# Retention rows transposed by DMA, and the group norm's weights folded into the output weights

**Trace summary.** The page is one execution under the profiler, slowest core; times in us unless marked ns, Lnnn a source line. Parts: engine busy times, 40 slices in busy tenths (PEclk is TensorE's granted clock), DMA queues, the critical chain, the costliest instruction groups (busy, mean ns, idle before and its releaser), DMA issues.

```text
span 819.1 us, 13957 instructions; the slowest of 8 cores (817.5 to 819.1 us)
## 1 busy us (share of the span) xinstructions
PE 791.7 (97%) x5014; PEld 427.1 (52%) x5014; DVE 368.8 (45%) x587; ACT 240.4 (29%) x452; POOL 194.8 (24%) x239
## 2 busy tenths in 40 slices
PE   3999997999999999999999999999999999999996
PEld 3885544555555555555555555555555544444442
DVE  4787576787787877622222222222222223222222
ACT  3587212445444454421111111111111111111111
POOL 5014025877755546200010100000000000000000
PEclk9999998999999999999999999999999999999998
DMA  8885957275422221146435353422111022333311
GB/s 180 179 244 130 189 81 120 73 162 158 139 105 78 79 102 54 52 111 130 76 66 89 52 102 54 83 47 44 35 27 25 1 81 103 109 123 106 124 54 64
DMA packets 24339, 78.40 MB, mean 96 GB/s; under 512 B 2816, under 2 KB 4608, under 8 KB 23504
## 3 DMA queue, kind: packets, MB, share of 16 engines
q0 software_dynamic: 8400, 27.79, 20.5%
q1 hardware_dynamic: 15648, 49.58, 19.0%
q10 hardware_dynamic: 224, 0.15, 0.1%
HBM read 85.70 MB, written 19.60 MB: 129 GB/s over the span
## 4 chain that ended last, share of the span: by engine, by line
PE 88%; DMA 3%; DVE 3%; issue 2%; POOL 1%; ACT 1%; DVEq 0%; SPq 0%; POOLq 0%; ACTq 0%
PE pb L963 19%; PE pb L967 19%; PE pb L1008 19%; PE pb L721 12%; PE pb L833 6%; PE pb L712 6%; DMA sb_X<-xp 2%; DMA sb_wd<-cwb 1%; PE pb L863 1%; PE pb L704 1%; PE pb L823 1%; PE pb L1016 1%; PE pb L770 1%; DVE sb_ht L1274 1%; DVE sb_ht L1277 1%
## 5 line engine op out<-in xcount | busy, mean ns | idle before, releaser
L1411 DVE TENSOR_TENSOR sb_ht<-pb,sb_sgate 128x422 bf16<-128x422 f32 (+1 forms) x110 | 65.9, 599 | 246.1 <-PE pb L967 246.1
L963 PE MATMUL pb<-sb_xt,sb_gu 128*128 128x422 bf16 (+1 forms) x880 | 175.5, 342 | 0.5 <-DVE sb_wd L1342 0.5
L967 PE MATMUL pb<-sb_xt,sb_gu 128*128 128x422 bf16 (+1 forms) x880 | 175.5, 342 | 0.0
L1008 PE MATMUL pb<-sb_wd,sb_ht 128*128 128x512 bf16 x704 | 152.1, 379 | 0.0
L1140 ACT ACTIVATE sb_sgate<-pb 128x422 f32<-128x422 f32 (+1 forms) x110 | 57.5, 523 | 244.9 <-PE pb L963 244.8
L967 PEld LDWEIGHTS pb<-sb_xt,sb_gu 128*128 128x128 bf16 x880 | 85.4, 97 | 72.2
L963 PEld LDWEIGHTS pb<-sb_xt,sb_gu 128*128 128x128 bf16 x880 | 85.3, 97 | 72.2 <-issue 0.7
L721 PE MATMUL pb<-sb_ht,sb_xt 128*128 128x512 bf16 (+1 forms) x528 | 122.0, 384 | 0.2
L1008 PEld LDWEIGHTS pb<-sb_wd,sb_ht 128*128 128x128 bf16 x704 | 68.9, 98 | 83.0
L712 PE MATMUL pb<-sb_xt,sb_wd 128*128 128x512 bf16 (+3 forms) x672 | 91.5, 296 | 2.2 <-DVE sb_xt L1191 2.2
L721 PEld LDWEIGHTS pb<-sb_ht,sb_xt 128*128 128x128 bf16 (+1 forms) x528 | 50.8, 99 | 56.2 <-issue 3.5
(11 more groups left out here) (123 smaller groups left out, 726.5 us busy)
## 6 DMA issues: line engine op xcount, KB each, us to landing
sb_X<-xp SPq DMA_DIRECT2D x32, 512.0 KB, 4.6
yp<-sb_X SPq DMA_DIRECT2D x32, 512.0 KB, 2.6
sb_gu<-gub POOLq DMA_DIRECT2D x22, 512.0 KB, 6.9
sb_X<-yp SPq DMA_DIRECT2D x16, 512.0 KB, 3.6
sb_wd<-wdb POOLq DMA_DIRECT2D x11, 512.0 KB, 9.1
sb_ht<-wretb POOLq DMA_DIRECT2D x4, 1024.0 KB, 23.4
sb_wd<-cwb POOLq DMA_DIRECT2D x12, 256.0 KB, 9.9
sb_wd<-srT SPq DMA_DIRECT2D x8, 256.0 KB, 3.1
```

Source lines behind the costliest of these rows:

```text
L963: ins = e.matmul(PB[bg][:, :c1 - c0], lhsT=GU[:, f % 3, kc, 0:128], rhs=XT[:, kc, c0:c1], start=(kc == 0), stop=(kc == 7))
L967: ins = e.matmul(PB[bu][:, :c1 - c0], lhsT=GU[:, f % 3, kc, 128:256], rhs=XT[:, kc, c0:c1], start=(kc == 0), stop=(kc == 7))
L1008: ins = e.matmul(PB[bk][:n, :], lhsT=HT[:, f, mcol(t):mcol(t) + n], rhs=WD[:, f, cb * 512:(cb + 1) * 512], start=(f == 0), stop=(f == NFF ...
L1411: e.tensor_tensor(out=HT[:, f, c0:c1], in0=PB[gu_banks(k)[1]][:, :c1 - c0], in1=sgate[:, k % 2, :c1 - c0], op=ALU.mult).then_inc(S["dve_ht ...
```

**Timings so far.**

- time, median of 3 runs: 821.68 us (821.61 to 822.95)
- the profiled execution's own time: 820.82 us
- its span, slowest core: 819.1 us (cores: 817.5 to 819.1)
- PE busy: 791.7 us, 97%
- DVE, ACT, POOL busy: 368.8, 240.4, 194.8 us
- mean granted TensorE clock, core shown: 0.993
- chain that ended last: PE 88%, DMA 3%, DVE 3%, issue 2%

**Computes.**

```python
# x: 2064 prompt rows (16 learned rows + 2048) and 64 sample rows per core, 1024 columns
z = rmsnorm(x, norm1_g) @ w_in                    # b, c, h, q, k, v, g: 512 columns each
conv_out = b * causal_conv3(c * h)                # 512 columns
o, S = retention(rope(q), rope(k), v, S0)         # 8 heads of 64, blocks of 128 rows
o = (o - mean(o)) * rsqrt(var(o) + 1e-5)          # within a head
o = o.reshape(N, L, 512) * ret_norm_g
ret_out = silu(g) * o
x = x + concat([conv_out, ret_out]) @ w_out       # 1024 x 1024
x = x + (silu(xn @ w_gate) * (xn @ w_up)) @ w_down  # xn = rmsnorm(x, norm2_g), 2816 wide
y = rmsnorm(x, final_norm_g)
```

**Change tried.** The rows of tile j now go from `ro` to blocks 4 to 7 of `MIXT` by one DMA transpose on SyncE's queue, ahead of the store of tile j-1's residual rows. The TensorE transposes, their eviction and the semaphores `pe_rotr` and `act_mixt` are gone. ScalarE multiplies the retention half of `WOUT` by `ret_norm_g` once, in step 2. What waited for `act_mixt` waits for the transposes' landing (`mixed_landed`), for `act_wo`, or, for the gate projection's PSUM bank, for `act_sg`.

```diff
+        def mixed_landed(w, j):
+
+            for r in range(2):
+                if (j + r) // 2:
+                    w.wait_ge("d_mx%d" % r, 16 * ((j + r) // 2))
+
         def y_stored(w, j):
 
             w.wait_ge("o_y%d" % ((L_FIN + j) % 4), 16 * (j // 4 + 1))
@@ -411,6 +417,15 @@
                 w.wait_ge("dve_xa1", j)
                 e.dma_start(out=y_rows(t), in_=X[:rows(t), (L_RES + j - 1) % 4, 0:D]).then_inc(
                     S["o_x%d" % ((L_RES + j - 1) % 4)], 16)
+
+            def mixed_rows(j):
+
+                t = ORDER[j]
+                n = rows(t)
+                w.wait_ge("dve_ro", j)
+                mixed_landed(w, j - 1)
+                e.dma_start_transpose(out=MIXT[:, 4:8, mcol(t):mcol(t) + n], in_=ro[:n, :]).then_inc(
+                    S["d_mx%d" % (j % 2)], 16)
 
             e.dma_start(out=Xm[:NMETA, 0:D], in_=meta).then_inc(S["d_xm"], 16)
             for t in range(1, 18):
@@ -442,6 +457,8 @@
             load_s0(0)
             load_s0(1)
             for i in range(3, NORD + 3):
+                if i - 2 <= NORD - 1:
+                    mixed_rows(i - 2)
                 if i >= 4:
                     store_x1(i - 3)
                 if 4 <= i < NORD - 1:
@@ -667,7 +684,7 @@
             rsqrt2(last - 1)
             rsqrt2(last)
 
-            w.wait_ge("pe_rotr", last)
+            mixed_landed(w, last)
             w.wait_ge("o_nrs0", 16 * 4)
             w.wait_ge("o_nrs1", 16 * 4)
             w.wait_ge("o_nrp", 16)
@@ -827,8 +844,8 @@
             def out_proj(j, cb):
                 t = ORDER[j]
                 n = rows(t)
-                w.wait_ge("act_mixt", j)
-                w.wait_ge("d_wout", 32)
+                mixed_landed(w, j)
+                w.wait_ge("act_wo", 1)
                 for kc in range(8):
                     ins = e.matmul(PB[cb][:n, :], lhsT=MIXT[:, kc, mcol(t):mcol(t) + n],
                                    rhs=WOUT[:, kc, cb * 512:(cb + 1) * 512], start=(kc == 0), stop=(kc == 7))
@@ -836,8 +853,8 @@
 
             def out_proj_samples():
 
-                w.wait_ge("act_mixt", SIDX)
-                w.wait_ge("d_wout", 32)
+                mixed_landed(w, SIDX)
+                w.wait_ge("act_wo", 1)
                 for kc in range(8):
                     i0 = e.matmul(PB[0][0:64, :], lhsT=MIXT[:, kc, 0:64], rhs=WOUT[:, kc, 0:512],
                                   start=(kc == 0), stop=(kc == 7))
@@ -845,14 +862,6 @@
                                   start=(kc == 0), stop=(kc == 7))
                 i0.then_inc(S["pe_wo0"], 1)
                 i1.then_inc(S["pe_wo1"], 1)
-
-            def rows_tr(j):
-                n = rows(ORDER[j])
-                w.wait_ge("dve_ro", j)
-                pr = pbf(3).rearrange("p (k n) -> p k n", k=8)
-                for hp in range(4):
-                    ins = e.transpose(out=pr[:, hp, :n], in_=ro[:n, hp * 128:(hp + 1) * 128], identity=ident[:n, :n])
-                ins.then_inc(S["pe_rotr"], 1)
 
             def norm2_tr(j):
                 n = rows(ORDER[j])
@@ -904,8 +913,6 @@
             project(3, 1, 1, "pe_k")
             scores(2)
             sample_products(0)
-            w.wait_ge("act_sg", 2)
-            rows_tr(1)
             values_and_state(2)
 
             for i in range(3, NORD):
@@ -919,7 +926,7 @@
                 w.wait_ge("dve_v", updates(i - 1))
                 w.wait_ge("dve_xt2", i - 4)
                 project(i, 2, 2, "pe_v")
-                w.wait_ge("act_mixt", i - 2)
+                w.wait_ge("act_sg", i - 1)
                 project(i, 3, 3, "pe_g")
                 queries_keys_tr(i)
                 w.wait_ge("dve_rq", i)
@@ -937,8 +944,6 @@
                     norm2_tr(i - 3)
                 if i - SIDX - 1 < 8:
                     sample_products(i - SIDX - 1)
-                w.wait_ge("act_sg", i)
-                rows_tr(i - 1)
 
 
             def gate_up(k):
@@ -957,7 +962,7 @@
                     w.wait_ge("dve_xa1", last)
                 elif k == GU_DRAIN + 2:
                     w.wait_ge("dve_xt2", last)
-                    w.wait_ge("act_mixt", last)
+                    w.wait_ge("act_sg", last)
                 w.wait_ge("dve_ht", gu_prev(k) + 1)
                 for kc in range(8):
                     ins = e.matmul(PB[bg][:, :c1 - c0], lhsT=GU[:, f % 3, kc, 0:128],
@@ -981,8 +986,6 @@
             gate_up(2)
             gate_up(3)
             norm2_tr(last - 1)
-            w.wait_ge("act_mixt", last - 1)
-            rows_tr(last)
             gate_up(4)
             w.wait_ge("dve_xa0", last - 1)
             out_proj(last, 0)
@@ -1098,16 +1101,14 @@
                 e.copy(out=Sbf[0:64, :, 0:64], in_=S32[0:64, :, :])
                 e.copy(out=Sbf[64:128, :, 64:128], in_=S32[64:128, :, :]).then_inc(S["act_Sbf"], 1)
 
-            def mixed_rows(j):
-                t = ORDER[j]
-                n = rows(t)
-                w.wait_ge("pe_rotr", j)
+            def scale_wout():
+
+                w.wait_ge("d_wout", 32)
                 w.wait_ge("dve_par", 2)
                 for hp in range(4):
-                    ins = e.activation(out=MIXT[:, 4 + hp, mcol(t):mcol(t) + n],
-                                       in_=pbf(3).rearrange("p (k n) -> p k n", k=8)[:, hp, :n], func=AF.Copy,
+                    ins = e.activation(out=WOUT[:, 4 + hp, :], in_=WOUT[:, 4 + hp, :], func=AF.Copy,
                                        scale=rng[:, hp:hp + 1])
-                ins.then_inc(S["act_mixt"], 1)
+                ins.then_inc(S["act_wo"], 1)
 
             for i in range(1, NORD):
                 n = rows(ORDER[i])
@@ -1130,8 +1131,8 @@
                              func=AF.Silu).then_inc(S["act_sg"], 1)
                 if i - 1 != SIDX:
                     state_copy(i - 1)
-                if i >= 2:
-                    mixed_rows(i - 1)
+                if i == 2:
+                    scale_wout()
 
             def silu(k):
                 (c0, c1) = FCH[GUI[k][1]]
@@ -1150,7 +1151,6 @@
             scale2(last - 1)
             silu(2)
             silu(3)
-            mixed_rows(last)
             silu(4)
             square2(last)
             silu(5)
@@ -1319,7 +1319,7 @@
                 n = rows(ORDER[j])
                 w.wait_ge("pool_gn", j)
                 w.wait_ge("pool_cg", j)
-                w.wait_ge("pe_rotr", j - 1)
+                mixed_landed(w, j - 1)
                 e.tensor_tensor(out=ro[:n, :].rearrange("p (h e) -> p h e", h=8),
                                 in0=sg[:n, j % 2, :].rearrange("p (h e) -> p h e", h=8),
                                 in1=gst[:n, j % 2, 16:24].unsqueeze(2).to_broadcast([n, 8, 64]),

```

More of the change, by code:

```diff
@@ L150 @@
     "pe_tr1", "pe_h", "pe_c", "pe_b", "pe_q", "pe_k", "pe_v", "pe_g", "pe_qtr", "pe_ktr", "pe_sc", "pe_pv", "pe_kv",
-    "pe_rotr", "pe_skv", "pe_wo0", "pe_wo1", "pe_tr2", "pe_gate", "pe_up", "pe_dn0", "pe_dn1", "pe_dz", "pe_zs",
-    "act_sq1", "act_xs1", "act_hsb", "act_cacc", "act_csq", "act_Sbf", "act_sg", "act_QK", "act_mixt",
+    "pe_skv", "pe_wo0", "pe_wo1", "pe_tr2", "pe_gate", "pe_up", "pe_dn0", "pe_dn1", "pe_dz", "pe_zs",
+    "act_sq1", "act_xs1", "act_hsb", "act_cacc", "act_csq", "act_Sbf", "act_sg", "act_QK", "act_wo",
     "act_sq2", "act_xs2", "act_silu", "act_ysq", "act_zsq",
@@ L163 @@
     "d_wret", "d_wout", "d_s0bf", "d_s00", "d_s01",
-    "d_gu0", "d_gu1", "d_gu2", "d_wd", "d_gf",
+    "d_mx0", "d_mx1", "d_gu0", "d_gu1", "d_gu2", "d_wd", "d_gf",
     "o_x0", "o_x1", "o_x2", "o_x3", "o_y0", "o_y1", "o_y2", "o_y3", "d_xz", "d_gz", "d_pairs", "o_z0", "o_z1", "o_nrs0", "o_nrs1", "o_nc", "o_nrp",
```

**Effect.** Run time went up by 0.94%.

The changed kernel takes 829.74 us (median of 5 runs) against 821.78 us: ratio 1.0094, 95% interval 1.0081 to 1.0107. It is slower by 8.0 us.

What follows compares the result with a forecast made beforehand. The prediction took TensorE to bound the pipeline over the row tiles: 821.7 - 3.7 (transposes saved) + 6.8 (stall for tile 3) = 824.8 us, range 817.6 to 833 us; faster 0.36, within 0.2% 0.12, slower 0.52.

Steps and rivals of the forecast that it cites:

- TensorE is the bound and loses 3.7 us of transposes: Pipeline over the row tiles: four transposes fewer before the next projection, 0.23 us each time, 3.7 us over 16 tiles.
- In step 2 nothing is gained: Step 2 of the pipeline: the four transposes hide in a wait for VectorE, so removing them saves nothing there.
- ScalarE's four passes over the output weights lie in a gap: ScalarE gains four passes over the output weights in a gap and loses 1.1 us a step that no one waited for.
- The transpose of tile 3 may crawl like the store issued beside the three loads: Early in the pipeline: if tile 3's transpose lands as slowly as the store at 165.07 us, TensorE stalls 6.8 us.
- Tile 4 adds nothing: Tile 4's transpose comes after 184.02 us, but TensorE is already late by the first stall, so nothing is added.
- The other side: Tile 3's transpose lands within its 6.2 us, tile 4's is under a microsecond late: 818.0 us; chance of faster 0.36.
- The larger loss: Whole pipeline: if each transpose takes over 9 us, every step waits; no separate chance given, slower overall 0.52.

**Why the prediction was right in its direction and mechanism, and short in one term.**

The main cause of the slowdown: one of the 17 transposes, tile 3's, is issued while the DMA engines carry three loads of feed-forward weights, lands after 13.9 us instead of 2.4 us, and TensorE waits 8.9 us for it on the slowest core (6.6 to 8.9 us on the eight) and then runs 1.55 us longer at the lower clock. Issuing the transpose before the sample state's store instead of behind it, and nothing else, brought the kernel from 829.7 to 821.3 us; leaving it where it was and moving the three loads to later steps brought it to 821.1 us. The direction was forecast, but the forecast loss was 3.1 us and the measured one 8.0 us.

- **TensorE is the bound and loses 3.7 us of transposes: right, slightly too large.** A late step became 0.22 us shorter, against 0.23 us forecast. With the transpose issued ahead of the state's store and the three loads issued in steps 12 to 14, so that no core waited for a transpose, the kernel took 818.42 us, 3.3 us less than before. The stretch from the first to the last product with the output weights shortened by 3.1 us: 15 transpose groups at 0.22 us are 3.3 us, and the wait ahead of the first gate product grew from 0.5 to 0.8 us.
- **In step 2 nothing is gained, since TensorE waits for VectorE anyway: right.** Its two waits there were 3.0 and 1.1 us and became one of 4.4 us.
- **ScalarE's four passes over the output weights lie in a gap: right.** With this scaling alone put into the kernel before, the time was 821.84 us, ratio 1.0001 (0.9991 to 1.001).
- **The transpose of tile 3 may crawl like the store issued beside the three loads, and then TensorE stalls 6.8 us: the right mechanism, and the term that was mis-sized.** It measured 8.9 us of stall and 1.55 us of slow restart, 10.5 us in all, where the forecast had 6.8 us. The forecast took the store's issue time, 165.07 us, and its wait, 13.0 us, for the transpose. In fact it went out at 166.59 us (the load ahead of it left 1.0 us later, 0.8 us of that because this core's pipeline runs later, and 0.5 us more passed from that load to the transpose) and took 13.9 us, while the product was due at 171.5 us instead of 171.25 us. And no term stood for the clock: a wait of 9 us does not cost TensorE only the wait. The granted clock was 0.53 in the 3.5 us behind it, which is the 1.2 GHz level. The Trainium skill, in "TensorE: Matmul & The Clock Gate", section "Wait — 56ns, not 53.3ns?", gives start-to-start times of 426.7 ns at the low and 215.7 ns at the high level for 512 columns; the trace agrees, with eight such multiplications in 3.44 us, 430 ns each.
- **Tile 4 adds nothing: right.** Its transpose went out at 187.07 us and TensorE, late by then, did not wait for it. With the first stall gone it did: 2.5 us on the slowest core when the transposes were moved ahead of the state's store and the loads left in step 4. That hidden second collision is why this remedy alone ended at 821.3 us. Moving the loads alone to steps 10 to 12 left no wait for tile 4, but put one of 2.0 us into step 10, where a load now stood just ahead of a transpose, and ended at 821.1 us.
- **The other side, a quick landing of the quarter-size transfer ahead of the store: it did not happen.** 128 KB took 13.9 us and the 512 KB store behind it 13.0 us. Size did not decide; what was being carried at the same time did: issued ahead of the three loads the same transpose landed in 2.5 us, and issued as late with the loads moved away in 2.6 us. A plain copy in its place also took 13.9 us, and the kernel 829.06 us. The forecast for this side also had tile 4's transpose late by less than a microsecond, which left out its landing: issued behind 184.02 us and landing in 2.4 us, it is over 2 us behind a product due at 184.29 us. Once the first stall was gone, TensorE waited 2.5 us for this transpose, which went out at 180.86 us and took 5.2 us to land.
- **The larger loss, each transpose over 9 us: it did not happen.** 16 of the 17 landed in 2.4 to 3.3 us on the slowest core.

The sum by what was measured, for the spans of the slowest cores: 819.1 - 3.3 + 8.9 + 1.55 + 0.8 (the first product starts at 159.1 us on this core and at 158.3 us on the one before; the means over the cores are 158.1 and 157.8 us, and single cores of the kernels run lie between 156.7 and 160.0 us, so most of this is the spread of the cores) = 827.1 us; the span is 827.3 us.

On the shared engines the Trainium skill says in "DMA: Bandwidth & Descriptors", section "Issuing engines are not separate DMA queues", that transfers of SyncE, ScalarE and GpSimd run on the same 16 DMA engines and interleave. The traces agree: on the slowest cores SyncE's transfers issued just behind GpSimd's three loads landed after 8.5 to 14.4 us, and the medians of the same kinds are 2.0 to 3.7 us.

What stays open: why a transfer of 128 KB, issued behind the loads, takes as long as they do (13.9 us against their median of 11.8 us on the slowest core). That was not tried. The runs show only that a copy of the same size is no quicker than the transpose, and that the stores and loads issued there are slowed too.

**What to carry to other kernels.**

Work moved from a busy engine to a DMA comes back as a deadline: for each such transfer write down when its data is ready, when its in-order queue lets it go, what else the DMA engines carry then, and when its reader is due. One miss among 17 cost three times what all of them saved. When a late transfer is found, look at the next one before costing the remedy, because the first stall may be hiding it.

**What the runs showed of the hardware.**

- A DMA transpose of 128x512 bf16 within SBUF lands in 2.4 us, and a plain copy of the same bytes in 2.3 us (medians, slowest core). Its issue holds SyncE's queue for 1.2 us (1.96 us for the one behind the three loads), a residual load's for 0.33 us.
- Beside three gate and up loads issued together (512 KB each at the destination) the 128 KB transpose took 11.2 to 13.9 us on the eight cores and the plain copy 11.6 to 14.2 us. With single loads the slowest transpose of each core took 8.1 to 9.5 us (loads in steps 10 to 12) and 6.4 to 7.9 us (steps 12 to 14). One third of the loads did not mean one third of the delay.
- After a wait of 8.9 us eight multiplications of 512 columns took 3.44 us (granted clock 0.53, the 1.2 GHz level), and from 184.0 us on the granted clock was 1.00 again. After a wait of 2.0 us, with the loads in steps 10 to 12, they took 2.74 us, and here the clock fell behind the wait: 1.00 before the restart, 0.80 and then 0.50 after it. After a wait of 2.5 us, with the transpose ahead of the state's store and the loads left in step 4, they took 1.89 us at a granted clock of 1.00. The length of the wait by itself did not say what clock came after it.
